# Whole-head against 32-row products in the level scores of two linear attentions, float32, one core

### What is the reference?

```python
b = jnp.cumsum(gb, axis=2)
diff = b[:, :, :, None, :] - b[:, :, None, :, :]
decay = jnp.where(causal, jnp.exp(jnp.where(causal, diff, 0.0)), 0.0)
scores = jnp.einsum('bhtd,bhsd,bhtsd->bhts', qb, kb, decay)
o = jnp.einsum('bhts,bhsv->bhtv', scores, ib) + ...
```

### What was edited?

At levels m = 2, 4, 8 and 16 the kernel before cuts each (head, block) pair into four blocks of 32 tokens, with one matmul for each: 32-m keys (m keys of the first stretch up to the last lower half in the block) against 16 queries, into rows of PSUM of its own. After it, one matmul takes all 128 keys of the pair against its 64 upper queries, into all 128 rows. What the four matmuls left out is now computed too, and the mask drops it as before. At m = 32 and m = 64 the matmuls have the same operands and the same targets as before, written in another way. Waits, signals, `between()` and what the other engines do are the same in the program.

```diff
                         for i in range(H):
                             at = (g * H + i) * P
-                            span = max(2 * m, 32)
-                            keys, queries = span - m, span // 2
-                            for b in range(P // span):
-                                a, c = at + b * span, i * 64 + b * queries
-                                q_up = halves(la["qt"][:, a:a + span], m)[1]
-                                ins = pe.matmul(ps[b * span:b * span + keys, 2 * (n % 2) + g, c:c + queries]
-                                                .rearrange("p (n m) -> p n m", m=m),
-                                                la["k"][:, a:a + keys], q_up, start=True, stop=True, skip_group_check=True)
+                            q_up = halves(la["qt"][:, at:at + P], m)[1]
+                            if m < 32:
+                                ins = pe.matmul(ps[:, 2 * (n % 2) + g, i * 64:i * 64 + 64].rearrange("p (n m) -> p n m", m=m),
+                                                la["k"][:, at:at + P], q_up, start=True, stop=True, skip_group_check=True)
+                                continue
+                            for b in range(64 // m):
+                                a = b * 2 * m
+                                ins = pe.matmul(ps[a:a + m, 2 * (n % 2) + g, i * 64 + b * m:i * 64 + b * m + m],
+                                                la["k"][:, at + a:at + a + m], la["qt"][:, at + a + m:at + a + 2 * m],
+                                                start=True, stop=True, skip_group_check=True)
                         ins.then_inc(la_scores, 1)
```

### What did one profiled run look like?

One profiled execution on the slowest core, in us unless ns is written; L12 is line 12 of the kernel. 1 busy time (PEld: TensorE's weight loads), 2 busy tenths in 40 slices (PEclk: granted clock), 3 DMA queues, 4 the chain that ended last, 5 costly groups with the idle time before them and its releaser, 6 DMA issues. The chain is left out here.

```text
span 1650.3 us, 26028 instructions
## 1 busy us (share of the span) xinstructions
PE 1612.3 (98%) x10007; PEld 1389.0 (84%) x10016; DVE 1183.4 (72%) x1778; ACT 861.7 (52%) x1212; POOL 71.1 (4%) x27
## 2 busy tenths in 40 slices
PE   7999999999999999999999999999999999999998
PEld 7977888888788887888889778888888888788887
DVE  2896787887577888666679976667666685766665
ACT  6334655663575556544566474445544465464443
POOL 6200000002500000000010000000000000000000
PEclk9999999999999999999999999999999999999999
DMA  8533567662335555555653335555555654435561
GB/s 287 188 104 128 179 189 210 202 184 108 115 128 204 178 189 171 192 198 182 223 169 129 102 115 190 192 186 196 175 195 185 223 176 146 152 125 196 178 203 77
DMA packets 211040, 283.42 MB, mean 172 GB/s; under 512 B 13196, under 2 KB 179075, under 8 KB 210963
## 3 DMA queue, kind: packets, MB, share of 16 engines
q1 hardware_dynamic: 209475, 278.18, 51.1%
q10 hardware_dynamic: 1488, 4.17, 0.8%
HBM read 280.88 MB, written 1.44 MB: 171 GB/s over the span
## 5 line engine op out<-in xcount | busy, mean ns | idle before, releaser
L579 ACT ACTIVATE w_hi<-raw 128x2048 fp32r<-128x2048 f32 x257 | 488.5, 1909 | 157.4 <-PE ps L2085 87.4
L1327 DVE TENSOR_TENSOR w_lo<-raw,w_hi 128x2048 fp32r<-128x2048 f32 x162 | 371.2, 2291 | 192.5 <-ACT w_hi L579 192.5
L2078 PE MATMUL ps<-x_pair,w_hi 128*128 128x512 f32 x1664 | 395.5, 390 | 0.0
L2078 PEld LDWEIGHTS ps<-x_pair,w_hi 128*128 128x128 f32 x1664 | 309.0, 188 | 62.0
L2085 PEld LDWEIGHTS ps<-x_pair,w_lo 128*128 128x128 f32 x1664 | 213.3, 191 | 8.1
L2085 PE MATMUL ps<-x_pair,w_lo 128*128 128x256 f32 x1664 | 215.9, 283 | 0.0
L1249 DVE TENSOR_TENSOR w_lo<-raw,w_hi 128x2048 fp32r<-128x2048 f32 x83 | 189.0, 2288 | 31.5 <-ACT w_hi L579 31.5
L1906 PE MATMUL ps<-x_pair,w_hi 128*128 128x256 f32 (+1 forms) x704 | 200.6, 285 | 3.7 <-DVE x_pair L1165 1.4
L1908 PE MATMUL ps<-x_pair,w_lo 128*128 128x256 f32 (+1 forms) x704 | 199.2, 283 | 0.0
L1907 PE MATMUL ps<-x_pair,w_hi 128*128 128x256 f32 (+1 forms) x704 | 199.1, 283 | 0.0
L1906 PE MATMUL ps<-w_hi,g_hi 128*128 128x512 f32 x480 | 187.5, 391 | 0.0
(11 more groups left out here) (187 smaller groups left out, 1707.5 us busy)
## 6 DMA issues: line engine op xcount, KB each, us to landing
raw<-in_ffn_w_in SPq DMA_DIRECT2D x80, 1024.0 KB, 5.1
raw<-in_ffn_w_out SPq DMA_DIRECT2D x44, 1024.0 KB, 4.9
raw<-in_ffn_w_up SPq DMA_DIRECT2D x40, 1024.0 KB, 5.1
raw<-in_ffn_w_down SPq DMA_DIRECT2D x22, 1024.0 KB, 5.5
raw<-in_hgrn_w_in SPq DMA_DIRECT2D x16, 1024.0 KB, 5.9
raw<-in_gla_w_in SPq DMA_DIRECT2D x12, 1024.0 KB, 5.2
raw<-in_hyb_w_in SPq DMA_DIRECT2D x10, 1024.0 KB, 6.0
raw<-in_ffn_w_in SPq DMA_DIRECT2D x16, 512.0 KB, 4.8
```

Source lines behind the costliest of these rows:

```text
L579: act.activation(w_hi[slot][:, :], raw[slot][:, :], ACT.Copy).then_inc(hi_done[slot], 1)
L1327: dve.tensor_tensor(w_lo[slot][:, :], raw[slot][:, :], w_hi[slot][:, :].bitcast(F32), ALU.subtract)\
L2078: pe.matmul(ps[:, bank, :], w_hi[s][:, at:at + P], x_pair[:, k, :, :].rearrange("p x t -> p (x t)"), start=k == 0, stop=False, skip_group_ ...
```

### How fast was the old version?

| | |
|---|---|
| median of 3 executions | 1654.07 us |
| lowest, highest | 1652.1, 1657.62 us |
| the profiled execution, its time | 1652.1 us |
| its span in the profile | 1650.3 us |
| TensorE busy | 1612.3 us (98%) |
| TensorE weight loads busy | 1389.0 us (84%) |
| VectorE busy | 1183.4 us (72%) |
| ScalarE busy | 861.7 us (52%) |
| granted TensorE clock, all slices | 9 tenths or more |
| records of the changed line, matmul | 912 of 10007 |

### Did it help?

New time over old: 1.0062, so slower.

The kernel after takes 1666.46 us (median of 6 executions, 1662.51 to 1668.03), the kernel before 1655.62 us beside it (6 executions). The ratio is 1.0062, with a 95% interval of 1.0048 to 1.0076: slower by 10.3 us (0.0062 x 1655.62; the interval is 7.9 to 12.6 us).

What follows compares the result with a forecast made beforehand. TensorE was taken to bound the kernel: 8.2 us in HGRN2 plus 3.8 us in GLA made 12.0, less likely under 1 us of absorbed waits, about +11 us. The forecast was 1665 us, range 1658 to 1670.

Steps and rivals of the forecast that it cites:

- TensorE sets the pace in both attentions: In both attentions' windows TensorE is busy nearly throughout, so what a group of products takes delays all that follows.
- The loads of the small matmuls hide behind each other: Before the change, small weight loads overlap: 64 HGRN2 records take 0.66 us, 10 ns each; 32 GLA records 0.36 us.
- The new form costs 105 ns a record: 128x128 weights with 64 float32 columns, read from the sparse attention: 8 records in 0.84 us, with the load setting the time.
- A HGRN2 group 1.02 us longer, a GLA group 0.48, together 12.0 us: At m = 2 to 16, eight HGRN2 groups add 8.2 us and eight GLA groups 3.8 us.
- TensorE's waits for VectorE take up to 1.8 us of it: In the attentions, the later TensorE takes up at most its 1.8 us of waiting for VectorE, likely under 1 us.
- The rival: 128-column loads hide behind the matmul before, fewer instructions offset them; group near 0.7 us, time near 1654; same-time chance 0.11.

### Why was the prediction right?

The main cause: one float32 matmul of 128 weight columns costs 106 ns a record, set by its weight load, while four matmuls of 16 to 30 weight columns into PSUM rows from 0, 32, 64 and 96 cost 10 ns a record, 41 ns for the four, because both their loads and their streaming run beside each other when the output rows are separate. (Each float32 matmul leaves two records.) At 16 records against 64 for eight (head, block) pairs that is 1.70 us against 0.66. The change thus made the kernel 10.3 us slower (1.0062, interval 1.0048 to 1.0076); 1665 us had been forecast, 11 more than the 1654 of before, and 1666.46 was measured.

- **TensorE sets the pace in both attentions, so each microsecond of a group reaches the end.** Held. The time between the first starts of two groups rose from 3.62 to 4.55 us in HGRN2 and from 3.31 to 3.66 us in GLA. All eight changed groups with the work between them took 29.17 us before and 36.61 after in HGRN2, 26.57 and 29.46 in GLA: 7.44 + 2.89 = 10.3 us, what the kernel lost. VectorE waited longer for these products (14.1 us before, 23.9 after) and took nothing off the path.
- **The loads of the small matmuls hide behind each other.** Held, but only half of it was seen. With all else kept and only the output rows of the four small matmuls made common, a group that took 0.62 to 0.68 us took 1.70 to 2.02 and the kernel lost 13.2 us. With 32 instead of 16 to 30 weight columns in four separate sets of rows, 128 for a pair as in the changed kernel, the group stayed near 0.66 us and the kernel within 0.2 us (medians of executions with a mean clock of 0.998 and above). The number of loaded columns is therefore not the cause. Nor are the useless products: with half of the queries left out of the changed kernel's matmuls, and so half of the products, a group still took 1.70 us. The Trainium skill, "TensorEngine Tiling (Array Packing)", section "Key Properties", says that different tiles can do LdWeights and Matmul in parallel; the two runs on the output rows agree with it, at 0.66 us in separate rows and up to 2.02 in common ones. The other half is the streaming, of which the prediction said only that its columns stay the same in number: 64 records of 16 columns took 0.66 us in four sets of rows, where 0.84 ns a column in one set of rows (512 columns in 0.43 us) makes 0.86 us, an estimate.
- **The new form costs 105 ns a record, read from the value products of the sparse attention, which had the same shape.** Held: 1.70 / 16 = 106 ns. That the load and not the streaming sets it was an inference in the prediction; it is borne out by streaming half of the queries, where the group still took 1.70 us, and by full scores with twice the streamed columns at 109 ns, while 64 weight columns in place of 128 brought the record to 67 ns. The Trainium skill, "TensorE: Matmul & The Clock Gate", section "LDWEIGHTS (loading the stationary operand)", has a load take its columns divided by 1.2 in ns, an estimate of 107 ns for 128; the trace agrees at this width. At 64 columns in one set of rows the rule gives 53 ns and the group shows 1.08 / 16 = 67.
- **A HGRN2 group 1.02 us longer, a GLA group 0.48, together 12.0 us.** The groups themselves grew by this much: 1.04 and 0.45 us, 11.9 together. What was left out is the distance in front of a group. A small group starts 0.32 us after the matmul before it and a new one 0.23 us, as the first load of 128 columns starts ahead of its matmul and that of a small group doesn't. Over sixteen groups this gives back about 1.5 us, and the measured sum is 10.3. The prediction passed over the row that points to it, 7.4 us in 21 stretches without a load before the small groups, all but 2.1 us of it gone after the change.
- **TensorE's waits for VectorE take up to 1.8 us of it, likely under 1 us.** Missed. Of the 1.8 us, 1.1 were waits of the weight loads for the masked copies (0.8 of them in GLA, and still 0.8 after), which no matmul's own wait shows. The other 0.68 us, a wait of a matmul before the last GLA group, is 0.68 us after as well. No piece of other work stands before that group any more, so the wait hangs on a chain that begins with TensorE's own previous group (it ends 1.73 us after the start of the m = 32 group in both kernels), and it moves along with TensorE. The nearly 1 us that was taken off for these waits happens to stand for the 1.5 us that fell away in front of the groups, so the nearness of 11 to 10.3 is partly luck.
- **The rival, full loads hidden under the streaming of 64 columns with a quarter of the instructions, near 1654 us.** Out. A quarter of the records took 2.6 times as long, and the load (106 ns) is longer than the streaming (54 ns, by the 0.84 ns a column).

How much of the 0.93 us between two HGRN2 groups is due to what, in time from one group's first start to the next one's: with one set of rows and 32 weight columns, against the same 64 queries, it is 0.37 us above before (0.34 to 0.37 at m = 4 to 16 in the same run); 64 weight columns bring it to 0.41, and 128 to 0.93. So about 0.35 us is the price of one set of rows even with short loads, of which 0.20 us is streaming that no longer runs side by side (0.86 - 0.66, the estimate above), and about 0.5 us the price of the load from 64 to 128 columns. Two sets of rows with 62 weight columns each cost 0.35 us. Why one set of rows with 32 weight columns costs 10 ns a record more than the 54 ns of streaming was not isolated.

### What carries over to other kernels?

Cut float32 matmuls with few streamed columns by output rows before joining them: four matmuls of up to 32 weight columns into four sets of 32 PSUM rows took 0.66 us for eight pairs where one of 128 took 1.70, though four times as many instructions were issued. Count the weight columns and the streamed columns of each set of rows by itself, and look in the trace for a line that already has the new shape: here its distance between records gave the price of a record to 1%. Measure a price from group to group, with the neighbours in it, and count a wait as slack only if it doesn't begin at the engine that is being delayed.

### What did the runs show of the hardware that was not expected?

- Matmuls of 16 streamed float32 columns that share output rows cost 26.6 ns a record with 16 weight columns (1.70 / 64) and the same with 24 (102.62 to 104.32 in that run), then 29.8 at 28 (92.90 to 94.81) and 31.6 at 30 (2.02 / 64); in four sets of rows all of them stay near 10 ns.
- Streaming overlaps too when the output rows are separate: records of 128 streamed float32 columns, of two heads that write rows 0 to 63 and rows 64 to 127, start 0.05 us apart (930.50 and 930.55 us before), where 0.84 ns a column in one set of rows makes 107 ns.
- A group whose matmuls have fewer than 128 weight columns starts 0.31 to 0.32 us after the full-width matmul before it, in every run and whatever its output rows; one with 128 starts 0.22 to 0.23 us after it. In the first case its first load waits for that start, in the second it is 0.23 us ahead.
- One set of rows is dear even with short loads: 32 weight columns and 64 streamed cost 1.04 / 16 = 65 ns a record, 64 weight columns 67 ns, 128 weight columns 106 ns.
- The granted clock fell from 1.00 to 0.53 of full speed, mostly the lower of its levels of 2.4 and 1.2 GHz, over 923 to 930 us of the profiled execution after. In the 13 us ahead of it TensorE was busy for 11.31 us; the execution before had the same 11.31 us at the same place in the program and kept 1.00. Executions with such a lower mean clock, of both kernels, are some 3.7 to 3.9 us longer. What decides it was not tried.
